# Down-projection tiles of the expert jobs: their transfers issued by ScalarE on its own queue instead of by SyncE

**Profile.** One profiled execution on the slowest core, in us unless ns is written; L12 is line 12 of the kernel. 1 busy time (PEld: TensorE's weight loads), 2 busy tenths in 40 slices (PEclk: granted clock), 3 DMA queues, 4 the chain that ended last, 5 costly groups with the idle time before them and its releaser, 6 DMA issues.

```text
span 1114.0 us, 26336 instructions
## 1 busy us (share of the span) xinstructions
PE 1101.2 (99%) x12042; PEld 860.5 (77%) x12042; DVE 306.3 (27%) x441; ACT 253.3 (23%) x376; POOL 27.9 (3%) x71
## 2 busy tenths in 40 slices
PE   9999999999999999999999999999999999999998
PEld 7768999999899875888877776776776777676554
DVE  4785645555565341100100100100100110110112
ACT  4765534334536631000000000000000000000000
POOL 0000000000000004000000000000000000000100
PEclk9999999999999999999999999999999999999999
DMA  9639999666056179999999999999999999999992
GB/s 337 226 120 310 314 352 305 238 218 210 31 190 227 57 278 414 398 418 415 397 417 416 399 417 417 396 417 416 397 418 417 396 417 417 397 417 416 414 360 104
DMA packets 101805, 370.98 MB, mean 333 GB/s; under 512 B 6392, under 2 KB 36128, under 8 KB 90432
## 3 DMA queue, kind: packets, MB, share of 16 engines
q1 hardware_dynamic: 92368, 343.78, 78.7%
q0 software_dynamic: 5184, 19.92, 5.3%
q10 hardware_dynamic: 4144, 5.59, 1.5%
HBM read 347.65 MB, written 21.63 MB: 331 GB/s over the span
## 4 chain that ended last, share of the span: by engine, by line
PE 95%; DVE 3%; ACT 1%; issue 1%; ACTq 0%
PE e_ps L915 42%; PE pair L915 20%; PE pair L525 9%; PE pair L526 9%; PE pair L527 9%; PE pair L561 1%; PE pair L587 1%; DVE up_lo L1567 1%; DVE dn_ring L1663 1%; PE pair L542 0%; PE pair L626 0%; DVE dn_ring L1672 0%; ACT up_hi L1060 0%; PE pair L815 0%; PE pair L804 0%
## 5 line engine op out<-in xcount | busy, mean ns | idle before, releaser
L915 PE MATMUL e_ps<-e_ring,work 128*32 128x384 f32 (+1 forms) x6144 | 489.9, 459 | 0.0
L915 PEld LDWEIGHTS e_ps<-e_ring,work 128*32 128x32 f32 x6144 | 336.3, 110 | 117.8 <-issue 13.8
L915 PE MATMUL pair<-dn_ring,e_mem 128*32 128x256 f32 (+1 forms) x2016 | 168.1, 450 | 0.0
L915 PEld LDWEIGHTS pair<-dn_ring,e_mem 128*32 128x32 f32 x2016 | 107.6, 110 | 46.1 <-issue 1.3
L525 PE MATMUL pair<-uT_hi,up_hi 128*128 128x256 f32 x480 | 136.4, 284 | 0.9 <-DVE uT_lo L1581 0.8
L1567 DVE TENSOR_TENSOR up_lo<-up_ring,up_hi 128x2048 fp32r<-128x2048 f32 x46 | 105.4, 2293 | 112.4 <-ACT up_hi L1060 112.4
L526 PE MATMUL pair<-uT_lo,up_hi 128*128 128x256 f32 x480 | 135.8, 283 | 0.0
L527 PE MATMUL pair<-uT_hi,up_lo 128*128 128x256 f32 x480 | 135.8, 283 | 0.0
L1060 ACT ACTIVATE up_hi<-up_ring 128x2048 fp32r<-128x2048 f32 x46 | 87.9, 1914 | 101.9 <-PE pair L527 97.2
L1375 ACT ACTIVATE e_mem<-e_ps 128x1152 f32<-128x1152 f32 (+1 forms) x16 | 16.8, 1051 | 363.5 <-PE e_ps L915 363.5
L915 PE MATMUL pair<-dn_more,e_mem 128*32 128x256 f32 (+1 forms) x1152 | 95.4, 450 | 0.1
(11 more groups left out here) (295 smaller groups left out, 778.1 us busy)
## 6 DMA issues: line engine op xcount, KB each, us to landing
e_ring<-in_moe_w_gate_up SPq DMA_DIRECT2D x64, 1536.0 KB, 23.4
e_ring<-in_moe_w_gate_up SPq DMA_DIRECT2D x64, 1280.0 KB, 20.8
dn_ring<-in_moe_w_down SPq DMA_DIRECT2D x56, 1024.0 KB, 23.4
dn_more<-in_moe_w_down SPq DMA_DIRECT2D x32, 1024.0 KB, 22.9
up_ring<-in_dense_w_gate_up SPq DMA_DIRECT2D x22, 1024.0 KB, 10.5
dn_ring<-in_dense_w_down SPq DMA_DIRECT2D x11, 1024.0 KB, 13.1
up_ring<-in_kv_w SPq DMA_DIRECT2D x4, 2048.0 KB, 8.5
x_rows<-q_T POOLq DMA_DIRECT2D x10, 768.0 KB, 6.5
```

The source lines that it names most:

```text
L915: return pe.matmul(out, a, w, start=start, stop=stop, tile_position=(0, THIRD * place), skip_group_check=True)
```

**Starting point.**

| | before |
|---|---|
| median time, 3 runs | 1114.09 us (1113.82 to 1114.17) |
| profiled execution: time, span | 1115.81 us, 1114.0 us |
| TensorE matmul (PE) busy | 1101.2 us, 99% |
| VectorE, ScalarE busy | 306.3 us, 253.3 us |
| SyncE's queue (q1): bytes, share of the DMA engines | 343.78 MB, 78.7% |
| ScalarE's queue (q10): bytes, share | 5.59 MB, 1.5% |

**Task.**

```python
def swiglu(u, w_gate_up, w_down):
    g, up = jnp.split(u @ w_gate_up, 2, axis=-1)
    return (jax.nn.silu(g) * up) @ w_down

def moe_ffn(u, router_w, w_gate_up, w_down):      # D_MODEL 1024, D_FF 2816, 8 experts, top 2
    ...
    y = jnp.zeros_like(tok)
    for e in range(N_EXPERTS):
        y = y + dense_gates[:, e:e + 1].astype(tok.dtype) * swiglu(tok, w_gate_up[e], w_down[e])
    return y.reshape(B, S, D)
```

**Change tried.** SyncE keeps the gate and up tiles, and the first six down tiles of the first job. All other down tiles are issued by ScalarE, between its SiLU, copy, fetch and save steps, after the same wait for a free slot. Tiles 6 to 10 of a job are issued in the iterations in which tiles 0 to 4 were used; tiles 0 to 5 of the next job follow in iterations 16, 18, 19, 21 and 22 (two in the last), after the copies of the result in iteration 22 and before its save. ScalarE's loop over jobs is written with the expert's number, so that it knows whose weights to load.

```diff
@@ SyncE
-            def job(k, e, next_e, first=False, last=False):
+            def job(k, e, next_e, last=False):
                 for step in range(E_UP):
                     i = step + E_RING
                     if i < E_UP or not last:
                         sp.wait_ge(up_used, tile_done(step, k))
                         expert_up(i % E_UP, e if i < E_UP else next_e)
-                    for m in range(STEPS):
-                        loaded_at = 7 if m == 5 else DN_STEP[m - 6] if m > 5 else DN_STEP[m + 6] - E_UP
-                        if step == loaded_at and not (first and m < E_DN_RING):
-                            sp.wait_ge(dn_used, job_free(m, k))
-                            expert_dn(m, e)
-
-            job(0, 0, 1, first=True)
+
+            job(0, 0, 1)
             with sp.Fori(1, NEXP - 1) as k:
                 job(k, k, k + 1)
@@ ScalarE
+            edn = moe_w_down[0].rearrange("e (m p b) n -> e p m (b n)", p=P, b=2)
+
+            def down_tile(m, k, e):
+
+                act.wait_ge(dn_used, job_free(m, k))
+                src = edn[bass.ds(e, 1), :, m, :]
+                act.dma_start(expert_dn_tile(m), src.rearrange("e p c -> (e p) c")).then_inc(expert_dn_in(m), 16)
+
-            def iteration(k, i, last=False):
+            def iteration(k, i, e, next_e, last=False):
                 if i == FIRST and not last:
                     fetch(k + 1)
...
                 if i % 8 == 3 and (i < E_UP or not last):
                     silu_step(k + i // E_UP, i % E_UP // 8)
+                for m in range(E_DN_RING, STEPS):
+                    if i == DN_STEP[m - E_DN_RING]:
+                        down_tile(m, k, e)
                 if i == DN_STEP[-1]:
                     result(k)
-                    if not last:
+                if not last:
+                    for m in range(E_DN_RING):
+                        if i == DN_STEP[min(m + E_DN_RING, STEPS - 1)]:
+                            down_tile(m, k + 1, next_e)
+                    if i == DN_STEP[-1]:
                         save(k)
...
             silu_step(0, 0, first=True)
             with act.Fori(0, NEXP - 1) as k:
-                job(k)
+                job(k, k, k + 1)
...
-            job(last_job, last=True)
+            job(last_job, NEXP - 1, None, last=True)
```

More of the change, by code:

```diff
@@ L1409, in iteration, with job @@
                     silu_step(k + i // E_UP, i % E_UP // 8)
+                for m in range(E_DN_RING, STEPS):
+                    if i == DN_STEP[m - E_DN_RING]:
+                        down_tile(m, k, e)
                 if i == DN_STEP[-1]:
                     result(k)
-                    if not last:
+                if not last:
[3 more added lines that the diff above has]
+                    if i == DN_STEP[-1]:
                         save(k)
-            def job(k, last=False):
+            def job(k, e, next_e, last=False):
                 act.activation(one_out[:, :], ones[0:1, 0:1], ACT.Silu)
                 for i in range(FIRST, E_UP + FIRST):
-                    iteration(k, i, last)
+                    iteration(k, i, e, next_e, last)
             silu_step(0, 0, first=True)
             with act.Fori(0, NEXP - 1) as k:
-                job(k)
+                job(k, k, k + 1)
             act.wait_ge(jobs_known, 1)
@@ L1425, in _ @@
             with act.If(last_job > NEXP - 1):
-                with act.Fori(NEXP - 1, JOBS - 1) as k:
-                    job(k)
-            job(last_job, last=True)
+                for c in range(1, CHUNKS):
+                    job(c * NEXP - 1, NEXP - 1, 0)
+                    with act.Fori(0, NEXP - 1) as e:
+                        job(e + c * NEXP, e, e + 1)
+            job(last_job, NEXP - 1, None, last=True)
         @block.gpsimd
```

**Effect.** The kernel now needs 0.88% more time.

The kernel became slower: 1124.3 us (median of 6 runs, 1121.84 to 1126.15) against 1114.13 us (1113.82 to 1114.77), a ratio of 1.0088 with a 95% interval of 1.0078 to 1.0098. The profiled execution took 1125.87 us, with a span of 1124.0 us; it was 1114.0 us before.

The account below looks back on a forecast made before the run. The prediction took TensorE to set the time, with transfers barely keeping up. The change removes no bytes and no matmul, so its terms summed to 0 us: 1114.2 us expected, range 1113.2 to 1119.

Parts of the forecast that it names:

- TensorE sets the period of a job: Expert jobs: one begins 85.29 us after the one before, with TensorE busy 80.00 us of 80.00 at full clock.
- the estimate of the shift: Tile landings with two queues: a down tile in under 10 us from 22.8, an up tile about 31 from 23.6.
- The fetch of the next job's rows: Fetch issued at 790.37 and used at 830.92 us: now queues behind two down tiles, some 10 us of 40 us.
- the sum of zero: Path that sets the end: the change removes no bytes and no matmul, so 0 us.
- transfers that keep up: Weight and row transfers of a job: barely keep up, an estimated 84.8 us at the undisturbed 417 GB/s.
- the 11 us "still spare": Gate and up slots: needed again after 42.6 us, tile landing in about 31 us, so 11 us still spare.
- The way to slower that it named: Steady sharing by two queues at 390 GB/s: 91 us a job, 5.5 us more over six or seven jobs, about 1130 us.
- the chance of 0.22 that it gave to slower: Whole kernel: chance 0.22 of slower, beside 0.72 for within 0.2% and 0.06 for faster.

**Why the prediction was wrong.**

The prediction was 1114.2 us, with nothing added to the kernel before and a range up to 1119; the kernel took 1124.3 us.

**Main cause, shown.** The same bytes moved at nearly the same rate (411 GB/s from 600 to 800 us, 410 before), but in another order. With the down tiles on a queue of their own, the DMA engines served nearly equal numbers of packets of both queues (253 and 251 in one stretch of 8 us), though SyncE's held five or six tiles by an estimate and ScalarE's one or two. Down tiles landed in 10 us in place of 23, ahead of need. Gate and up tiles were pushed back: late in the run, from 854 to 1053 us, they landed 31.9 to 44.2 us after their issue, before 19.9 to 29.1 (where the trace has the landing). TensorE, which waited for no transfer of the expert jobs before, waited for five of them, 9.1 us in all. Only delaying the issue of the down tiles by two or three slots, on the same two queues and by the same engine, gave 1115.43 us in place of 1124.3. About half of the loss fell in the two jobs before the last, half in the last.

Of the Trainium skill, the page *DMA: Bandwidth & Descriptors*, section *Queues, rings and completion order*, says that each DMA engine takes turns between the queues that have work, a packet at a time; the nearly equal packet counts here agree. Its section *Issuing engines are not separate DMA queues* says that issuing from several engines saves no more than the time of issuing. On the rate this case agrees (410 and 411 GB/s). On the time it shows that the second queue is not neutral, as it changed the order and cost 0.9%.

**What held.** TensorE sets the period of a job: 85.29 us before, and 85.29 us after, from 704 to 790 us. For the middle of the run the estimate of the shift was about right, though the prediction gave a reason (the outstanding bytes stay the same) and no sum for it: an up tile in about 31 us (from 600 to 800 us 30.7 and 28.8 were measured for the two sizes), a down tile in under 10 (9.6 for the four slots of `dn_ring`, but 16.2 for the two of `dn_more`). The fetch of the next job's rows took 17.3 us to land in place of 11.1 from 600 to 800 us, and its copy ran on time.

**The step that failed: the sum of zero rested on transfers that keep up.** The prediction took a job's 35.4 MB at the undisturbed 417 GB/s, 84.8 us, just under the 85.29 us of a job. But the window it read beside that had a mean of 410 GB/s, as there are dips near each save and fetch. 35.4 MB / 410 is 86.3 us, an estimate of 1 us too slow per job. A lead that shrinks is not the same as a lead. The kernel before shows this as well: its 1536 KB tiles landed 18.0 us after issue from 440 to 525 us and 26.6 us from 952 to 1037, six jobs later, which is 1.4 us more with each job. It ended before its lead did. After the change the same tiles began at 24.0 us and TensorE first waited at 913 us: as long as the lead lasted, overtaking made no wait. With 1.9% of a job's bytes left out, the changed kernel took 1114.13 us (ratio 1.000). That agrees, but is not a clean test, as those bytes were half of the tile for which TensorE waits first.

**The second step that failed: the 11 us "still spare".** The prediction set a landing time of 31 us against 42.6 us until a slot is needed again. The 42.6 us are a mean, from the start of one use to the start of the next. The slot of a job's last gate and up tile is free only 35.6 us ahead of TensorE's need (from 877.56 to 913.16 us in the trace after), so that 4 to 5 us were spare at the predicted landing time. And that time was one of the middle of the run. Late in the run the median was 35.6 us; the two tiles that TensorE waited for in the jobs before the last took 37.3 us, and the last tile of all 43.12.

**A place that the prediction did not look at: the end.** In one queue the last gate and up tile goes ahead of the last five down tiles, and TensorE needs them in that order. In two queues the down tiles went ahead, and the last up tile landed at 1095.6 us, with 18 us of work still behind it. Holding back the last job's five down tiles alone gave 1119.65 us.

**The way to slower that it named** was a lower rate, 390 GB/s and 1130 us. That did not happen: the rate stayed at 410. So the chance of 0.22 that it gave to slower had the right side with the wrong mechanism.

**What stays open.** The best of the delayed kernels is still 0.12% (0.02% to 0.22%) above the kernel before. In its trace TensorE waits 0.9 us for ScalarE's copy in the last job; the rest of the 1.5 us was not followed. How much of the loss goes when the shortage of a job alone is removed, no run shows cleanly. Nor was it tried whether tiles dealt to both queues in the order of need would keep the time.

**What to carry to other kernels.**

A single queue is also an order: if it is deep in transfers issued in the order of need, moving some of them to a second queue gives those a share of the engines by turns, and takes it from whatever is needed sooner. Before splitting, compare the bytes of a period with the mean rate, dips included, and follow the landing time through the run to its last tile; if it grows, the lead is being eaten and overtaking can come out as a wait. Measure the spare time from the moment a slot comes free to the moment its next tile is needed, tile by tile, and go by the shortest. If a second queue is wanted all the same, issue its tiles as late as they can be used, above all those of the last round, and let nothing stand ahead of the issuing engine's own work on the critical path.

**What the runs showed of the hardware.**

- Two queues with work got nearly equal numbers of packets, whatever their bytes and depth: 251 packets with 1.86 MB against 253 with 1.45 MB in 8 us after the change, and 217 against 227 in another 7 us (654 to 661 us).
- Late in the run, from 854 to 1053 us, the issue of one gate or up tile took SyncE 0.37 to 8.0 us after the change, 3.5 in the median, and 0.37 to 7.0 us before it, 1.8 in the median; from 440 to 525 us it took 0.37 to 0.40 us in both. Landing times count from the start of the issue. What holds the issue up, the trace doesn't say.
- A wait can cost more than its length: after TensorE's wait of 3.31 us the granted clock was 0.67 on average from 1090 to 1095 us, a mixture of its two levels of 1.2 and 2.4 GHz, and the tile took 4.94 us. After the waits of 1.45 to 1.96 us, and without a wait, such a tile took 3.44 us. This was seen once.
